# A first group of vectors in eight places, norms on 128 columns, and output tables on VectorE

**Profile.** The page is one execution under the profiler, slowest core; times in us unless marked ns, Lnnn a source line. Parts: engine busy times, 40 slices in busy tenths (PEclk is TensorE's granted clock), DMA queues, the critical chain, the costliest instruction groups (busy, mean ns, idle before and its releaser), DMA issues.

```text
span 2119.8 us, 37552 instructions
## 1 busy us (share of the span) xinstructions
PE 1976.4 (93%) x14838; PEld 1672.1 (79%) x14838; DVE 1499.8 (71%) x2273; ACT 706.6 (33%) x1126; POOL 603.1 (28%) x465
## 2 busy tenths in 40 slices
PE   3999999997999899999989999998999999879997
PEld 0778778775977688888768888886888898779996
DVE  8969768757944894867989486347577777755555
ACT  2322222223243421221243122225455555426332
POOL 2244674654933120211422021131000000022113
PEclk6999999998899999999999999999999999989999
DMA  8365665656633354543435353232111111114553
GB/s 326 135 249 183 216 221 189 211 176 251 243 104 119 138 189 147 178 161 139 179 119 198 119 195 130 92 92 72 42 42 51 52 42 47 37 61 159 179 179 98
DMA packets 85633, 305.04 MB, mean 144 GB/s; under 512 B 9856, under 2 KB 21632, under 8 KB 76032
## 3 DMA queue, kind: packets, MB, share of 16 engines
q1 hardware_dynamic: 80896, 285.41, 39.4%
q0 software_dynamic: 2304, 9.44, 1.1%
q10 hardware_dynamic: 2304, 8.39, 1.0%
HBM read 275.94 MB, written 27.26 MB: 143 GB/s over the span
## 4 chain that ended last, share of the span: by engine, by line
PE 78%; DVE 11%; POOL 3%; ACT 3%; issue 3%; DVEq 1%; DMA 1%; SPq 0%; ACTq 0%; POOLq 0%
PE PS L228 39%; PE PS L219 6%; PE PS L221 6%; PE PS L220 6%; PE PS L1653 6%; PE PS L1640 6%; DVE wlo L264 2%; DVE rstd L386 1%; PE PS L1071 1%; PE PS L620 1%; POOL hidl L603 1%; PE PS L1236 1%; PE PS L1045 1%; ACT whi L258 1%; DVE raw L1332 1%
## 5 line engine op out<-in xcount | busy, mean ns | idle before, releaser
L264 DVE TENSOR_TENSOR wlo<-raw,whi 128x1024 fp32r<-128x1024 f32 x314 | 477.4, 1560 | 82.1 <-ACT whi L258 80.2
L228 PE MATMUL PS<-hh,whi 128*128 128x512 f32 (+1 forms) x1536 | 442.6, 370 | 36.3 <-DVE hl L407 29.3
L228 PE MATMUL PS<-hl,whi 128*128 128x512 f32 (+1 forms) x1536 | 438.2, 367 | 0.0
L228 PE MATMUL PS<-hh,wlo 128*128 128x512 f32 (+1 forms) x1536 | 437.8, 366 | 0.0
L258 ACT ACTIVATE whi<-raw 128x1024 fp32r<-128x1024 f32 x300 | 301.3, 1052 | 278.0 <-PE PS L221 246.1
L228 PEld LDWEIGHTS PS<-hh,whi 128*128 128x128 f32 x1536 | 277.1, 191 | 91.2 <-issue 34.8
L228 PEld LDWEIGHTS PS<-hl,whi 128*128 128x128 f32 x1536 | 279.3, 190 | 47.1
L228 PEld LDWEIGHTS PS<-hh,wlo 128*128 128x128 f32 x1536 | 279.0, 190 | 47.0
L601 POOL CAST hidh<-gt 128x512 f32 (+2 forms) x88 | 61.9, 704 | 858.3 <-DVE gt L549 858.3
L219 PE MATMUL PS<-hidh,whi 128*128 128x512 f32 (+1 forms) x704 | 257.9, 366 | 12.0 <-POOL hidl L603 9.4
L221 PE MATMUL PS<-hidh,wlo 128*128 128x512 f32 (+1 forms) x704 | 255.4, 363 | 0.0
(11 more groups left out here) (336 smaller groups left out, 2818.3 us busy)
## 6 DMA issues: line engine op xcount, KB each, us to landing
modw<-in_mod_w SPq DMA_DIRECT2D x72, 1024.0 KB, 5.0
raw<-in_w_gdn SPq DMA_DIRECT2D x32, 512.0 KB, 4.1
cxd<-cx POOLq DMA_DIRECT2D x16, 576.0 KB, 4.0
cxS<-cxd SPq DMA_DIRECT2D x8, 1152.0 KB, 5.7
raw<-in_w_f0p0a SPq DMA_DIRECT2D x16, 512.0 KB, 7.0
vwd<-vws ACTq DMA_DIRECT2D x16, 512.0 KB, 6.4
raw<-in_w_f0p1a SPq DMA_DIRECT2D x16, 512.0 KB, 5.9
raw<-in_w_glu SPq DMA_DIRECT2D x16, 512.0 KB, 4.5
```

The lines of the kernel that those rows point to most:

```text
L228: ended = pe.matmul(dst, of[:, slot, c:c + P], moving, start=first and part_ == 0, stop=last and part_ == 2)
L264: dve.tensor_tensor(wlo[:, s, c], raw[:, s, c], whi[:, s, c].bitcast(F32), ALU.subtract)\
```

**Starting point.**

| | us |
|---|---|
| time, median of 3 | 2126.27 |
| the profiled execution's own time | 2121.65 |
| its span | 2119.8 |
| TensorE matmul busy | 1976.4 (93%) |
| VectorE busy | 1499.8 (71%) |
| ScalarE busy | 706.6 (33%) |
| GpSimd busy | 603.1 (28%) |
| TensorE share of the chain that ended last | 78% |
| VectorE share of the same chain | 11% |

**Reference program.**

```python
def ada_norm(x, g, shift, scale):
    return rms_norm(x, g) * (1.0 + scale) + shift      # rms_norm: x * rsqrt(mean(x*x) + EPS) * g, float32
def swiglu(h, w13, w2):
    a, b = jnp.split(h @ w13, 2, axis=-1)
    return (jax.nn.silu(a) * b) @ w2
# SEQ 256 latent + 256 context tokens, D_MODEL 1024, D_FF 2816, DEPTH 2; all float32
def reference(...):
    for i in range(DEPTH):                             # cx, the context tokens, in the same way with mc
        mx = (silu(c) @ mod_w[i] + mod_b[i]).reshape(bsz, N_MOD, 1, D_MODEL)
        mc = (silu(c_ctx) @ mod_w[i] + mod_b[i]).reshape(N_MOD, 1, 1, D_MODEL)
        x = x + 0.5 * mx[:, 2] * swiglu(ada_norm(x, norm_g[i, 0], mx[:, 0], mx[:, 1]), ffn_w13[i, 0], ffn_w2[i, 0])
        hx = ada_norm(x, norm_g[i, 1], mx[:, 3], mx[:, 4])
        ox, oc = s5_mixer(hx, hc, ...) if i == 0 else gdn_mixer(hx, hc, ...)
        x = x + mx[:, 5] * ox
        x = x + 0.5 * mx[:, 8] * swiglu(ada_norm(x, norm_g[i, 2], mx[:, 6], mx[:, 7]), ffn_w13[i, 1], ffn_w2[i, 1])
    return rms_norm(x, final_g)
# s5_mixer: per direction and group of 16 channels, h[t] = abar * h[t-1] + B u[t] (complex), y = Re(C h) + d u.
# The kernel works in blocks of 8 steps, with tables of powers of abar (pw, et) times B (bx) and C (cx).
```

**Change tried.**

- Entry: x and the small parameters are loaded ahead of the group-0 steps. These steps go to eight places (the two slots, three in `m0`, three in the room of `et`), so none waits for a slot. ScalarE squares all eight tiles of x, and TensorE sums them; GpSimd has no part in the first norm. The first block of weights is loaded ahead of the last two steps.
- Squarings of complex numbers take four VectorE operations and not six, and five of the eight squarings move from ahead of the first norm into the first weight block's slot.
- Norms: the mean is taken with four matmuls of 32 output rows and a quarter of the tokens each, so that root and reciprocal act on 128 columns (64 for 256 tokens); four more matmuls with a broadcast column of the identity spread the result to all partitions (`spread_pe`). ScalarE keeps a copy in SBUF; the first pieces read PSUM.
- `cx` is computed on VectorE, one slot later than on GpSimd; GpSimd only starts its stores.

The diff, cut to its core (declarations, the waits of later groups and the list of calls of spread_pe are left out):

```diff
@@ -318,11 +320,24 @@
             if m:
                 for q in range(2):
                     act.wait_ge(x_ready[q], 1 + X_BEFORE[m])
+                act.activation(tmp[:, KT - 1, c0:T], x[:, KT - 1, c0:T], ACT.Square).then_inc(sq_ready, 1)
             else:
                 act.wait_ge(par_in, 16 * NPAR)
-            act.activation(tmp[:, KT - 1, c0:T], x[:, KT - 1, c0:T], ACT.Square).then_inc(sq_ready, 1)
+                for k in range(KT):
+                    act.activation(sq0[:, k, :], x[:, k, :], ACT.Square).then_inc(sq_ready, 1)
             act.wait_ge(ss_ready, m + 1)
-            act.activation(std[:, c0:T], PS[:, sums_bank(m), c0:T], ACT.Sqrt, bias=epst[:, 0:1]).then_inc(std_ready, 1)
+            n = (T - c0) // 4
+            act.activation(std[:, 0:n], PS[:, sums_bank(m), 0:n], ACT.Sqrt, bias=epst[:, 0:1]).then_inc(std_ready, 1)
+        def keep_rstd(act, m):
+            c0 = NORMS[m][2]
+            act.wait_ge(nt_ready, pieces_before(m) + 2 * len(halves(c0)))
+            act.activation(rstd[:, c0:T], PS[:, sums_bank(m), c0:T], ACT.Copy).then_inc(rstd_kept, 1)
+        def kept_before(m):
+            return sum(k != "s5" for _, _, _, k in NORMS[:m])
         def shift_act(act, m):
             layer, n, c0, feeds = NORMS[m]
@@ -338,20 +353,50 @@
                     if k in (3, 5, 7):
                         keep_turned(act, (k - 3) // 2)
                 return
-            with act.Fori(0, KT) as k:
+            def high_part(k):
                 for j, w in enumerate(halves(c0)):
                     act.wait_ge(nt_ready, b + len(halves(c0)) * k + j + 1)
                     shift = mods[:, layer, bass.ds(3 * n * KT + k, 1), w:w + 1].rearrange("p a b -> p (a b)")
                     act.activation(part(hh, k, w, feeds == "gdn"), part(tmp, k, w, False), ACT.Identity,
                                    bias=shift).then_inc(hh_ready, 1)
+            high_part(0)
+            keep_rstd(act, m)
+            with act.Fori(1, KT) as k:
+                high_part(k)
         def norm_pe(pe, m):
             c0 = NORMS[m][2] if m < len(NORMS) else CTX
-            pe.wait_ge(sum_step, SUM_STEPS * (m + 1))
-            dst = PS[:, sums_bank(m), c0:T]
-            pe.matmul(dst, const("mean"), std[:, c0:T], start=True, stop=False)
-            pe.wait_ge(sq_ready, m + 1)
-            pe.matmul(dst, const("mean"), tmp[:, KT - 1, c0:T], start=False, stop=True).then_inc(ss_ready, 1)
+            if m:
+                pe.wait_ge(sum_step, SUM_STEPS * m)
+            n = (T - c0) // 4
+            def sums(t, first, last_):
+                for q in range(4):
+                    last = pe.matmul(PS[32 * q:32 * q + 32, sums_bank(m), 0:n], const("mean")[:, 0:32], t[:, c0 + n * q:c0 + n * q + n],
+                                     start=first, stop=last_, tile_position=(0, 32 * q))
+                return last
+            if m == 0:
+                for k in range(KT):
+                    pe.wait_ge(sq_ready, k + 1)
+                    last = sums(sq0[:, k, :], k == 0, k == KT - 1)
+                last.then_inc(ss_ready, 1)
+                return
+            sums(std, True, False)
+            pe.wait_ge(sq_ready, KT + m)
+            sums(tmp[:, KT - 1, :], False, True).then_inc(ss_ready, 1)
+        def spread_pe(pe, m):
+            c0 = NORMS[m][2] if m < len(NORMS) else CTX
+            n = (T - c0) // 4
+            pe.wait_ge(rstd_ready, m + 1)
+            for q in range(4):
+                last = pe.matmul(PS[:, sums_bank(m), c0 + n * q:c0 + n * q + n], const("eye")[:, 32 * q:32 * q + 1].to_broadcast([P, P]),
+                                 rstd[:, 0:n], start=True, stop=True)
+            last.then_inc(rstd_spread, 1)
         def squares_pool(pool, m):
@@ -360,44 +405,41 @@
             u0 = 1 + X_BEFORE[m] - KT // 2
             def updated(q, n):
-                if m:
-                    pool.wait_ge(x_ready[q], u0 + n)
+                pool.wait_ge(x_ready[q], u0 + n)
             def square(dst, dt):
                 xv = x[:, bass.ds(dt, 1), c0:T].rearrange("p a t -> p (a t)")
                 pool.tensor_tensor(dst[:, c0:T], xv, xv, ALU.mult).then_inc(sum_step, 1)
-            if m == 0:
-                pool.wait_ge(par_in, 16 * NPAR)
             updated(0, 1)
             square(std, 0)
             with pool.Fori(0, KT // 2 - 1) as i:
                 for q in range(2):
                     updated(1 - q, i + 1 + q)
                     square(rstd, 2 * i + 1 + q)
-                    pool.wait_ge(sum_step, SUM_STEPS * m + 4 * i + 2 * q + 2)
+                    pool.wait_ge(sum_step, SUM_STEPS * (m - 1) + 4 * i + 2 * q + 2)
                     pool.tensor_tensor(std[:, c0:T], std[:, c0:T], rstd[:, c0:T], ALU.add).then_inc(sum_step, 1)
-                    pool.wait_ge(sum_step, SUM_STEPS * m + 4 * i + 2 * q + 3)
+                    pool.wait_ge(sum_step, SUM_STEPS * (m - 1) + 4 * i + 2 * q + 3)
         def norm_dve(dve, m):
             layer, n, c0, feeds = NORMS[m]
             hs = halves(c0)
             dve.wait_ge(std_ready, m + 1)
-            dve.reciprocal(rstd[:, c0:T], std[:, c0:T]).then_inc(rstd_ready, 1)
-            dve.wait_ge(rstd_ready, m + 1)
+            dve.reciprocal(rstd[:, 0:(T - c0) // 4], std[:, 0:(T - c0) // 4]).then_inc(rstd_ready, 1)
             if m == 0:
                 split_lo(dve, 0, 0)
                 mods_take(dve, 0)
             dve.wait_ge(mods_ready, mods_done(layer, n, 1))
             b = pieces_before(m)
-            def scale(k):
+            def scale(k, kept=True):
                 for w in hs:
                     dve.scalar_tensor_tensor(
                         out=tmp[:, bass.ds(k, 1), cols(w)].rearrange("p a t -> p (a t)"),
                         in0=x[:, bass.ds(k, 1), cols(w)].rearrange("p a t -> p (a t)"),
                         scalar=gs[:, layer, n, bass.ds(k, 1), w:w + 1].rearrange("p a b -> p (a b)"),
-                        in1=rstd[:, cols(w)], op0=ALU.mult, op1=ALU.mult).then_inc(nt_ready, 1)
+                        in1=rstd[:, cols(w)] if kept else PS[:, sums_bank(m), cols(w)],
+                        op0=ALU.mult, op1=ALU.mult).then_inc(nt_ready, 1)
             def low_part(k):
                 for j, w in enumerate(hs):
@@ -409,14 +451,18 @@
                         scalar=mods[:, layer, bass.ds(3 * n * KT + k, 1), w:w + 1].rearrange("p a b -> p (a b)"),
                         in1=part(hh, k, w, turned).bitcast(F32), op0=ALU.add, op1=ALU.subtract).then_inc(norm_done, 1)
+            dve.wait_ge(rstd_spread, m + 1)
             if feeds == "s5":
                 for k in range(KT):
-                    scale(k)
+                    scale(k, False)
                     if k in (5, 7):
                         place_inputs(dve, (k - 5) // 2)
                 return
-            scale(0)
-            with dve.Fori(0, KT - 1) as k:
+            scale(0, False)
+            scale(1, False)
+            low_part(0)
+            dve.wait_ge(rstd_kept, kept_before(m) + 1)
+            with dve.Fori(1, KT - 1) as k:
                 scale(k + 1)
                 low_part(k)
             low_part(KT - 1)
@@ -424,13 +470,13 @@
         def final_dve(dve):
             m = len(NORMS)
             dve.wait_ge(std_ready, m + 1)
-            dve.reciprocal(rstd[:, CTX:T], std[:, CTX:T]).then_inc(rstd_ready, 1)
-            dve.wait_ge(rstd_ready, m + 1)
+            dve.reciprocal(rstd[:, 0:(T - CTX) // 4], std[:, 0:(T - CTX) // 4]).then_inc(rstd_ready, 1)
+            dve.wait_ge(rstd_spread, m + 1)
             with dve.Fori(0, KT) as k:
                 dve.scalar_tensor_tensor(
                     out=tmp[:, bass.ds(k, 1), CTX:T].rearrange("p a t -> p (a t)"),
                     in0=x[:, bass.ds(k, 1), CTX:T].rearrange("p a t -> p (a t)"), scalar=fg[:, bass.ds(k, 1)],
-                    in1=rstd[:, CTX:T], op0=ALU.mult, op1=ALU.mult).then_inc(fin_ready, 1)
+                    in1=PS[:, sums_bank(m), CTX:T], op0=ALU.mult, op1=ALU.mult).then_inc(fin_ready, 1)
         def loop(eng, n, written_out, body):
@@ -611,13 +657,29 @@
                     for j in range(KT // 2):
                         tables_pool(pool, BASE[f"f{f}p{p}b"] + j)
+        def first_group(k):
+            if k < MS:
+                return modw[:, k, :]
+            if k < 5:
+                return m0[:, k - 2, :]
+            return et[:, (k - 5) // 2, 32 * ((k - 5) % 2):32 * ((k - 5) % 2) + 32, :].rearrange("p a b -> p (a b)")
+        def mods_landed(eng, g, k):
+            if g == 0 and MS <= k < 6:
+                eng.wait_ge(mod0_in[k // 2 - 1], 32)
+            else:
+                eng.wait_ge(mod_in[k % MS], 16 * ((KT * (g - 1) + k) // MS + 3 if g else 1 + (k >= 6)))
         def mods_step(pe, g, k, bank):
             if k == 0 and g:
                 pe.wait_ge(mod_rows, g)
-            pe.wait_ge(mod_in[k % MS], 16 * ((KT * g + k) // MS + 1))
+            mods_landed(pe, g, k)
```

(80 more changed lines are left out.)

**Outcome.** The kernel needs nearly the same time, 0.33% less.

| | before | changed |
|---|---|---|
| median, us (12 executions each) | 2124.50 | 2116.61 |
| lowest to highest, us | 2121.29 to 2127.04 | 2114.47 to 2124.31 |
| ratio, 95% interval | | 0.9967 (0.9957 to 0.9977) |
| span of the profiled execution, us | 2119.8 | 2114.9 |
| GpSimd busy, us | 603.1 | 433.5 |

The change makes the kernel 7 us faster (0.0033 of 2124.5), by the interval 5 to 9 us. The forecast was 20 us, a time of 2106 us in a range of 2095 to 2118. Timed again later, beside the experiments, the same kernel had the ratio 0.9976 (0.9965 to 0.9987), 5 us.

A forecast was written before the change was run, and what follows sets the result against it. The prediction took VectorE's program order to hold TensorE at the entry, loading after the change, and a 3.36 us reciprocal in each later norm's chain. Entry 8, norms 11 and cx 1 made 20 us: 2106 us, range 2095 to 2118.

The forecast's parts named there:

- the entry: Start of the kernel up to the first weight blocks: 13 us gained by earlier loading, 5 given back, net 8 us.
- the norms: Five later norms: reciprocal, root and mean shortened, spreading added, 2.3 us gained each, 11 us in all.
- cx: First feed-forward layer: GpSimd's table operations no longer run beside VectorE's, which takes 96 more operations; gain of 1 us.
- the first weight matmul: At the entry: last step lands near 33 us, some 6 us of work follow, matmul starts near 39 us, 13 gained.
- the five squarings that moved: In the first weight block's slot, which had no slack: 20 VectorE operations of about 0.26 us give 5 us back.
- the spreading: In each later norm, getting the result to all partitions adds about 1.2 us.
- The mean's 0.7 us: In each of the five later norms, the mean was to lose some 0.7 us.
- a reciprocal of 3.36 us: In the chain of each of five later norms; on a quarter of the columns estimated at 0.9 us.
- The strongest way to the other side: First feed-forward layer: VectorE saturates, some 25 table slots each delay TensorE about 1.2 us; about 2137 us; slower 0.04.

**Why the prediction was wrong.**

The forecast was 2106 us (2095 to 2118), 20 us faster; the kernel took 2116.61 us and became 7 us faster. The direction was right, and that the time lies inside the range, at its slow end, is in part luck: the entry gave 8 to 9 us less than forecast and the norms 6.5 to 8 less, while cx gave 2 to 5 more. Two terms of the sum were mis-sized, and one of them, the entry, lacked a price. In what follows the lead is the time by which the changed kernel is ahead at the same event.

**The entry, forecast as 8 us, gave about nothing, and that is the main cause.** It was forecast that VectorE's order holds the entry and that loading would hold it after the change. That is what the trace shows: the reciprocal came at 22.85 us and not at 43.52, and the last load ended the wait. The forecast gained 13 us at the first weight matmul and gave 5 back for the five squarings that moved. Measured were 7.7 gained and 5.5 given back, and then 2.7 lost to the clock, which the sum did not have.
- The first weight matmul was forecast at 39 us and came at 44.5. The last of the eight steps that make the first modulation vectors had its data at 35.3 us, not 33. And 9.2 us of work lay behind that, not 6: the step itself 1.98 us, which the forecast did not list, its rows 0.61, the matmuls that turn the rows onto the partitions 1.88, the matmuls that spread the norm's result to all partitions 1.92, 2.6 from the first scaling to the first matmul, and short gaps between them. The turning took 1.06 us in the kernel before, at a granted clock of 1.00; here it and the spreading ran at 0.50.
- The squarings moved into the first weight block's slot were forecast to give 5 us back. They gave back 5.5, so this term held: the lead fell from 7.7 to 2.2 us at the third block, where TensorE had stood idle for 5.46 us behind VectorE.
- The stop they cause had a second price that was left out. After those 5.46 us TensorE's granted clock was 0.80 of full speed from 76 to 90 us, and the third block took 13.9 us and not 11.2. That took the remaining lead.

The kernel with the new entry alone, its squarings included, took 2125.15 us, ratio 1.0004 (0.9995 to 1.0013) to the kernel before. In it the clock fell a second time, behind a wait of 2.55 us for GpSimd at the first block of the feed-forward layer's second weights, so part of its cost is that. With all of the change, but the five squarings put back ahead of the first norm, where VectorE had an idle stretch while the loads ran, the kernel took 2109.61 us against 2119.15 for the change beside it: 9.5 us (7 to 14 by the intervals), of which its trace shows 5.0 as the shorter stop and 2.3 as the clock. The other 2.2 are traced to nothing and lie within the interval. The forecast had the 5 us of that stop in its sum, but not the clock.

**The norms, forecast as 11 us, gave 3 to 4.5.** The reciprocal came out as forecast (0.95 us for 128 columns, from 3.36) and so did the root. The step that failed is the price of the spreading, forecast as 1.2 us: its four matmuls in float32, eight passes, take 2.0 us, since TensorE runs them at the low clock (granted 0.50) after its pause in the norm. At the last norm, where the granted clock was 1.00, the same eight passes of 64 columns took 1.12 us, against 1.98 at the 6th. Two counts were off too. The mean's 0.7 us were counted at all five norms, where at the 2nd, 3rd and 5th ScalarE's table load of 1.28 us hides the mean. And a reciprocal of 3.36 us was counted at all five, where the 6th has only 256 tokens and had one of 1.76. By the traces the gain up to the first scaled tile is 0.5 us each at the 2nd, 3rd and 5th norm, 2.0 at the 4th and -0.3 at the 6th, 3.2 in all; at the 5th nothing of it is left at the end of its tiles (leads of 3.2 us ahead of it and 3.2 behind it). With the later norms put back on all columns the kernel was 3.0 us slower by the medians and 4.5 by the ratios (1 to 8 by the intervals).

**cx on VectorE, forecast as 1 us, is worth 3 to 6.** Here the forecast was too low. The strongest way to the other side was that VectorE saturates, and that did not happen: from 200 to 300 us it is busy 80.9 us, 3.4 more than before, with 30 more instructions. The 96 operations of cx take 72.8 us on VectorE, 0.76 us each, where GpSimd took 1.36 to 1.80. What paid for most of that is that VectorE's own operations got shorter once GpSimd was quiet. By the list of groups (mean ns behind the comma), first the kernel before, then the changed one:

```profile
L967 DVE TENSOR_TENSOR bx<-sB,pw 128x512 f32<-128x512 f32 x32 | 34.0, 1061 | 0.5
...
L1080 DVE TENSOR_TENSOR cx<-cx,t 128x576 f32<-128x576 f32 x32 | 24.3, 759 | 1.1
...
L1042 DVE TENSOR_TENSOR bx<-sB,pw 128x512 f32<-128x512 f32 x32 | 22.0, 688 | 0.5
```

The first operation of bx took 1061 ns in the mean before and takes 688 now. It was 688 as well with cx moved alone in the kernel before, and 1011 with cx put back on GpSimd in the changed kernel. The forecast said that these operations should get shorter and put no number to it. The Trainium skill says in "SBUF — State Buffer", section "🔬 SBUF: two separate sides", that VectorE with two SBUF inputs and GpSimd take turns on one pair of ports, each for a whole instruction. That agrees: the longer times are gone where GpSimd no longer works on tables. What the trace shows of the move's worth is a wait of TensorE for GpSimd at the first block of the layer's second weights. With cx on GpSimd and the new entry TensorE idled 2.74 us there and not 0.62, the granted clock of the next 10 us was 0.66 and not 1.00, and it was 5.0 us behind after that block; in 12 executions the kernel took 5.6 us more (3 to 9 by the intervals). Its one profiled execution made 5 us up again between the 5th norm and the 6th, in part because the clock stayed up there where it fell in the other. In the kernel before the wait was 1.59 us and the clock held; there the move alone gave 3.0 us (0.6 to 5.5), of which its trace shows 1. How much of the rest is chance stays open.

The parts measured one at a time, entry about -1, norms 3 to 4.5, cx 3 to 5.6, add up to 5 to 9 us; the change gave 5 and 7 us in its two timings.

**What to carry to other kernels.**

- Before work is moved "off the critical path", look at the slot it goes to. Ahead of the third block VectorE had no slack, and 5 us there cost over 7; in the wait for loads at 22 to 28 us the same 5 us cost nothing.
- A stop of TensorE can have two prices, the stop and the stretch at the low clock behind it: in the first feed-forward layer 5.5 us idle cost 2.7 more, and 2.7 us idle cost about 3 more, where waits of 0.6 and 1.6 us had no second price. The length alone does not say whether the second one comes, so look at the granted clock behind each stop.
- Matmuls that stand behind a pause are to be priced at the low clock: the spreading took 1.98 us at 0.50 and 1.12 at 1.00.
- Making an elementwise step a quarter as wide pays only if getting the result back to all partitions is cheaper than what it saves. Here 2.4 us of reciprocal were bought with 2.0 us of matmuls, and at 256 columns the trade was a loss.

**What the runs showed of the hardware.**

- At the first block of the second weights, some 157 us in, the clock fell after a pause of 2.74 us of TensorE (0.66 granted from 158 to 168 us) and after one of 2.55 us in the kernel with the entry alone, and held after 1.59 us in the kernel before.
- Late in the second layer, between 1865 and 1883 us, the profiles of all these kernels show the same pause of 1.84 us. Behind it the granted clock was 0.53 in the kernel before (1877.8 to 1880.4 us) and 0.59 in the second profile of the changed kernel (1875.4 to 1878.0 us), and it stayed at 1.00 in the two kernels that differ from these two in cx alone; there it held even behind the next pause, of 3.33 us. So the length of one pause does not settle whether the clock falls, and single executions come apart by a microsecond or two there.
- Four float32 matmuls with 128x128 weights took 1.9 to 2.1 us in a row at the low clock, with 128 columns or with 64, as long as the two full-width mean matmuls had taken before the change (1.12 + 0.87 us); at the full clock those of 64 columns took 1.12 us.
- A reciprocal on VectorE took 3.35, 1.75, 0.95 and 0.55 us for 512, 256, 128 and 64 columns, 6.25 ns for each column and 0.15 us besides.
